# State-space layer of a hybrid decoder step: input rows centred early, two tiles regrouped by copies, a split input turn and two scans per step

## The chip, the cores and the metric

One Trainium2 chip, one of its cores. The metric is the device time of one execution in microseconds (us); lower is better. TensorE's granted clock has two levels, 1.2 and 2.4 GHz, which the profile shows as 0.5 and 1.0.

## The reference

One inference step of a four-layer decoder on 512 prompt rows and 8 sample rows of width 1024. The layers mix tokens by a gated recurrence, by sparse attention, by a complex diagonal state space (S5), and by the recurrence again; each mixer is followed by a squared-ReLU MLP, and every sub-layer ends in `x = LayerNorm(alpha * x + sublayer(x))`. What the change touches is the LayerNorm at the end of the second layer's MLP and the S5 mixer of the third:

```python
def layer_norm(x, g, b):
    mu = jnp.mean(xf, -1, keepdims=True)
    var = jnp.mean(jnp.square(xf - mu), -1, keepdims=True)
    return ((xf - mu) * lax.rsqrt(var + LN_EPS) * g + b).astype(x.dtype)
...
def s5_mixer(x, h0_re, h0_im, a_re, a_im, log_dt, b_re, b_im, c_re, c_im, d_skip, w_glu, b_glu):
    ...
    _, _, hr, hi = lax.associative_scan(combine, (a_l_re, a_l_im, bu_re, bu_im), axis=1)
    y = jnp.einsum('nlgp,gkp->nlgk', hr, c_re) - jnp.einsum('nlgp,gkp->nlgk', hi, c_im)
    y = y.reshape(n, l, D_MODEL) + d_skip * x
    g = jax.nn.gelu(y).astype(x.dtype)
    val, gate = jnp.split(g @ w_glu + b_glu, 2, axis=-1)
    out = val * jax.nn.sigmoid(gate)
```

## The kernel before

Activations lie features by rows: `x` holds 8 tiles (KT) of 128 features by 520 columns, 512 prompt and 8 sample. Each engine has its own instruction stream, written out by hand; semaphores tie them together, and the order in each stream is the order of the code. Weights come as 512 KB chunks over SyncE's DMA queue (two slots `raw`), ScalarE rounds a chunk to `wh`, and GpSimd, or in some stages VectorE (`low_of`), computes the rest `wl`; TensorE multiplies three products per chunk.

**Ahead of S5.** While TensorE runs the second matrix of the second layer's second MLP half (8 output tiles of two chunks each), VectorE does, per tile m: the discretised input and output matrices P and Q of S5 tile m (`products`, L1593), two `low_of`, the residual add (`residual`, L1371) and the row sum. Before tile 0 it clears the buffers that P and Q are built in (L1632, L1633). ScalarE squares the residual rows (`squares`, L714) and issues the stores of P and Q to memory; after the last tile it issues the loads of P, rotation table and Q of tile 0 (`load_first`, L827).

**The norm.** TensorE averages sums and squares over the features (`stats`, L2100); VectorE forms the variance, ScalarE takes Ln and Exp for the reciprocal deviation, and VectorE centres and scales row by row (`norm`, L1461: L1473 subtracts the mean, L1476 multiplies). ScalarE adds the shift (`shifted`, L781), once to `xp`, regrouped by position within blocks of four, and once to `x`.

**S5.** Prompt positions are taken in 128 blocks of 4. TensorE needs the inputs as `xr`, where the 4 positions of a block lie on 4 groups of 32 partitions. `xp` goes to memory and comes back in that order over SyncE's queue (`regroup_out`, `regroup_in`), first tiles 0 and 1, then 2 to 7 (GROUPS). Sample columns are copied by ScalarE (`new_samples`, `old_samples`). A step k of 8 is then: TensorE transposes P in two parts (`turn_inputs`, L2443; ScalarE copies each part to `ptr`, `p_turned`), `block_inputs` (L2454) into `mb`, `block_kernels` (L2468; ScalarE copies the result to `t0s`, `kernels_out`), and `outputs` (L2482). VectorE's `states` (L1878) turns the block inputs by the rotation table, scans with the decay (L1893), turns back and writes `hb`. ScalarE then does the gelu and SyncE's queue carries the result through memory into place (`store_y`, `bring_back`). TensorE's order in the loop is

```python
for k in range(KT):
    if k + 1 < KT:
        block_inputs(k + 1)
    if k < KT - 1:
        outputs(k)
    if k + 1 < KT:
        block_kernels(k + 1)
    if k + 2 < KT:
        turn_inputs(k + 2)
```

and then the gated linear layer begins with the tiles that are done (`lead`). `outputs(k)` waits for `hb` of step k and for `t0s`; `block_inputs(k+1)` waits for VectorE to have read `mb` of step k.

## Time and profile before

| what | value |
|---|---|
| three runs, median (lowest, highest) | 2906.78 us (2905.51, 2907.26) |
| the profiled execution | 2904.88 us, of which the span is 2903.2 us |
| mean granted clock | 0.979 |
| 1490 to 1524 us, last MLP matrix | PE busy 34.00 of 34, DVE 33.23, ACT 8.08, POOL 4.72 |
| 1524 to 1553 us, norm and entry | PE 9.26 of 29, DVE 22.66, ACT 15.01, clock 0.66 |
| 1568 to 1645 us, steps of S5 | PE 68.35 of 77, DVE 72.64, ACT 34.92, clock 0.98 |

PE is TensorE, DVE VectorE, ACT ScalarE, POOL GpSimd, SP SyncE. The share of busy time is an average over stages; the three windows show the stretch that the change touches, some 120 of 2903 us.

### The profile page before, as it was taken

To read this page: it belongs to the slowest core of one execution; us is meant where nothing else is said; L and a number is where in the kernel's file an instruction comes from. 1 tells how busy PE (TensorE), PEld (TensorE's weight loads), DVE (VectorE), ACT (ScalarE), POOL (GpSimd) and SP (SyncE) were. 2 spreads that over 40 slices of the span, in tenths; PEclk is the share of its full clock that TensorE was granted. 3 is DMA by queue.
4 is the path that set the end of the run, shared out by engine and by line. 5 is a ranking of instruction groups with operands and counts; after the bars stand their busy time and mean duration, and the time that the engine had idled before them with its cause. 6 is when DMAs were issued, how large, how long until landed. Compare 5 with 4: busy or idle time off the path is not lost.

```text
span 2903.2 us, 55354 instructions
## 1 busy us (share of the span) xinstructions
PE 2765.5 (95%) x22280; PEld 2688.5 (93%) x22280; DVE 1561.9 (54%) x2501; ACT 1066.7 (37%) x1727; POOL 940.2 (32%) x481
## 2 busy tenths in 40 slices
PE   7999899999999999999996898999999998999997
PEld 7999899999978899999995798999989998999997
DVE  5555474062336643788798647416255555570542
ACT  4555442122432334322225424212255555421222
POOL 1000444445433225444310255444520001544442
PEclk9999999999989999999998999999999999999998
DMA  4333223332233442334257422323333332232321
GB/s 158 100 103 97 70 82 92 94 88 93 82 129 117 161 142 63 110 102 138 75 205 238 129 74 87 94 89 92 91 104 90 104 104 68 76 101 93 94 87 66
DMA packets 129477, 303.47 MB, mean 105 GB/s; under 512 B 11570, under 2 KB 61362, under 8 KB 129178
## 3 DMA queue, kind: packets, MB, share of 16 engines
q1 hardware_dynamic: 75552, 226.72, 25.7%
q10 hardware_dynamic: 48346, 54.71, 5.8%
q0 software_dynamic: 5408, 19.66, 1.9%
q8 instruction: 119, 1.95, 0.3%
q14 instruction: 52, 0.43, 0.0%
HBM read 266.88 MB, written 36.79 MB: 105 GB/s over the span
## 4 chain that ended last, share of the span: by engine, by line
PE 41%; DVE 6%; ACT 2%; issue 2%; DMA 1%; POOL 1%; ACTq 0%; SPq 0%; DVEq 0%; POOLq 0%
PE lp L1974 11%; PE lp L1976 11%; PE lp L1975 11%; PE mb L2145 1%; DVE pqb L1479 1%; DVE pqb L1605 1%; DMA raw<-in_wstream 1%; DVE wl L1612 1%; PE mb L2464 1%; POOL wl L548 1%; PE lp L2477 1%; DVE lw L1433 0%; PE mb L2162 0%; DVE xl L1448 0%; PE lp L2494 0%
## 5 line engine op out<-in xcount | busy, mean ns | idle before, releaser
L1974 PE MATMUL lp<-xh,wh 128*128 128x260 f32 x3712 | 1076.1, 290 | 14.8 <-POOL wl L548 4.5
L548 POOL TENSOR_TENSOR wl<-raw,wh 128x1024 fp32r<-128x1024 f32 x307 | 766.5, 2499 | 904.7 <-ACT wh L698 518.1
L1976 PE MATMUL lp<-xh,wl 128*128 128x260 f32 x3712 | 1052.9, 284 | 0.0
L1975 PE MATMUL lp<-xl,wh 128*128 128x260 f32 x3712 | 1050.1, 283 | 0.0
L1974 PEld LDWEIGHTS lp<-xh,wh 128*128 128x128 f32 x3712 | 703.4, 189 | 35.1 <-issue 20.3
L1975 PEld LDWEIGHTS lp<-xl,wh 128*128 128x128 f32 x3712 | 703.1, 189 | 0.6
L1976 PEld LDWEIGHTS lp<-xh,wl 128*128 128x128 f32 x3712 | 702.6, 189 | 0.0
L1974 PE MATMUL lp<-hh,wh 128*128 128x260 f32 x2048 | 579.0, 283 | 0.0
L1976 PE MATMUL lp<-hh,wl 128*128 128x260 f32 x2048 | 578.7, 283 | 0.0
L1975 PE MATMUL lp<-hl,wh 128*128 128x260 f32 x2048 | 576.9, 282 | 0.0
L1974 PEld LDWEIGHTS lp<-hh,wh 128*128 128x128 f32 x2048 | 385.4, 188 | 0.1
L1976 PEld LDWEIGHTS lp<-hh,wl 128*128 128x128 f32 x2048 | 385.2, 188 | 0.0
L1975 PEld LDWEIGHTS lp<-hl,wh 128*128 128x128 f32 x2048 | 385.1, 188 | 0.1
L706 ACT ACTIVATE wh<-raw 128x1024 fp32r<-128x1024 f32 x216 | 227.7, 1055 | 279.7 <-PE lp L1976 123.4
L1937 DVE TENSOR_TENSOR hl<-lw,hh 128x520 f32 x128 | 298.1, 2329 | 15.8
L698 ACT ACTIVATE wh<-raw 128x1024 fp32r<-128x1024 f32 x173 | 182.4, 1056 | 269.3 <-PE lp L1976 208.9
L1309 ACT ACTIVATE lw<-lp 128x520 f32<-128x520 f32 x124 | 75.0, 605 | 441.2 <-PE lp L1976 427.7
L560 POOL TENSOR_TENSOR xl<-mixA,xh 128x520 fp32r<-128x520 f32 x16 | 21.2, 1352 | 612.9 <-DVE qk L1699 581.2
L1378 DVE SCALAR_TENSOR_TENSOR r<-x,lp 128x520 f32<-128x520 f32 x53 | 36.9, 696 | 333.9 <-PE lp L1976 308.1
L1935 DVE TENSOR_TENSOR lw<-lw 128x520 f32<-128x520 f32 x128 | 112.0, 875 | 183.5 <-ACT lw L1309 179.2
L569 POOL TENSOR_TENSOR lw<-lw 128x520 f32<-128x520 f32 x56 | 77.3, 1381 | 230.6 <-ACT lw L721 212.2
L2001 PE MATMUL lp<-xh,wh 128*128 128x260 f32 x352 | 103.0, 314 | 34.6 <-DMA lbp<-in_lbp 15.4
(373 smaller groups left out, 3455.0 us busy)
## 6 DMA issues: line engine op xcount, KB each, us to landing
raw<-in_wstream SPq DMA_DIRECT2D x389, 512.0 KB, 3.6
s<-in_s_in ACTq DMA_DIRECT2D x16, 512.0 KB, 4.7
vb<-hg_v ACTq DMA_DIRECT2D x16, 512.0 KB, 5.0
out_hg_s<-s ACTq DMA_DIRECT2D x16, 512.0 KB, 3.3
pg<-in_kpages POOLq DMA_DIRECT2D x16, 512.0 KB, 5.7
pg<-in_vpages POOLq DMA_DIRECT2D x16, 512.0 KB, 5.1
s_q<-pqb ACTq DMA_DIRECT2D x8, 640.0 KB, 6.8
qn<-s_q SPq DMA_DIRECT2D x7, 640.0 KB, 6.0
```

Of the source, the lines that this page charges most:

```text
L548: pool.tensor_tensor(wl[:, s, :], raw[:, r_, :], wh[:, s, :].bitcast(F32), ALU.subtract).then_inc(w_low, 1)
L569: pool.tensor_tensor(rsq, rsq, lw[:, 2 + m % 2, :], ALU.add).then_inc(sq_added, 1)
L698: act.activation(wh[:, s, :], raw[:, r_, :], ACT.Copy).then_inc(w_high, 1)
L706: act.activation(wh[:, n % SPL, :], raw[:, n % RAW, :], ACT.Copy).then_inc(w_high, 1)
L1309: act.activation(halves(lw[:, 6 + c % 2, :]), out_banks(T, half == 0 and i is first and c == 2), ACT.Relu).then_inc(tile_out, 1)
L1378: dve.scalar_tensor_tensor(halves(r[:, m, :]), halves(x[:, m, :]), ALPHA, src, ALU.mult, ALU.add).then_inc(tile_out, 1)
L1935: link.step(dve.tensor_tensor(hq, lw[:, 6 + c % 2, :], lw[:, 6 + c % 2, :], ALU.mult))
L1937: dve.tensor_tensor(lo, hq, hi.bitcast(F32), ALU.subtract).then_inc(h_ready, 1)
L1974: pe.matmul(bank(T, h), wh[:, slot, w], hi[:, k0 + k, t], start=first, stop=False)
L1975: pe.matmul(bank(T, h), wh[:, slot, w], lo[:, k0 + k, t], start=False, stop=False)
L1976: ins = pe.matmul(bank(T, h), wl[:, slot, w], hi[:, k0 + k, t], start=False, stop=last)
L2001: pe.matmul(out, wh[:, slot, w], xh[:, k, t], start=k == 0, stop=False)
```

## The change

- The clears of the buffers for P and Q move from VectorE to GpSimd (same sizes, two halves each); the clear of `t0s` moves to GpSimd too, and the diagonal `di` comes from memory instead of being built on VectorE.
- `load_first` only loads P of tile 0, ahead of the last `squares`; the other first loads are issued by SyncE.
- A new `norm_s5` copies the mean as soon as it is there, centres four rows before the deviation is known, in place in `r`, and the other four between the scalings. ScalarE squares the copied mean.
- Tiles 0 and 1 reach `xr` by copies of 32 partitions by 128 positions: of tile 0 eight on ScalarE and eight on GpSimd, of tile 1 sixteen on GpSimd, each waiting for the one before. Tiles 2 and 3 and then 4 to 7 go through memory. ScalarE's shifts of rows 2 to 7 lie further on in its stream, in and ahead of step 0.
- In `states` two scans of 512 stand for eight of 128, with a decay row that ScalarE writes (`decay_rows`; a zero stands at each start), and the copy of the old sample state into `hb` moves to ScalarE.
- In the loop the two parts of `turn_inputs` stand on either side of `outputs`.

```diff
...
...
-    t0s = rf[:, 3 * D:3 * D + NP_].rearrange("p (t n) -> p t n", n=P)
-    yg = rf[:, 3 * D + NP_:4 * D].rearrange("p (t b) -> p t b", b=NB)
+    t0s = rf[:, 0:NP_].rearrange("p (t n) -> p t n", n=P)
+    yg = rf[:, NP_:D].rearrange("p (t b) -> p t b", b=NB)
...
-    di = rf[0:32, 0:D].rearrange("p (t c) -> p t c", c=32)
+    di = cslot[0:32, 0:D].rearrange("p (t c) -> p t c", c=32)
...
+    def turned_block(k, t, q):
+        return (xr[32 * q:32 * q + 32, 4 * k + t, NS:NS + NB],
+                x[32 * t:32 * t + 32, k, 0:NP_].rearrange("p (b j) -> p j b", j=BLK)[:, BLK - 1 - q, :])
...
-    GROUPS = [slice(0, 2), slice(2, KT)]
+    COPIED = 2
+    GROUPS = [slice(COPIED, 4), slice(4, KT)]
...
+        sp.wait_ge(chunk_done, y5["c"])
+        load_rot_q(0)
+        load_p(1)
+        load_rot_q(1)
+        load_direct()
+        load_p(2)
         regroup_out(0)
         regroup_in(0)
-        load_p(1)
-        load_rot_q(1)
-        regroup_out(1)
-        load_p(2)
-        regroup_in(1)
+        load_p(3)
         for k in range(KT):
             store_y(k)
             if k + 2 < KT:
                 load_rot_q(k + 2)
             if k == 0:
-                load_p(3)
+                regroup_out(1)
             if k == KT - 1:
                 sp.wait_ge(*low_count(y5["c"] + AHEAD))
...
             bring_back(k)
+            if k == 0:
+                regroup_in(1)
             if k + 4 < KT:
                 load_p(k + 4)
...
+                pool.wait_ge(stats_ready, passes[ln])
+                pool.memset(decay2[:, :, :, 0:1], 0.0).then_inc(consts_set, 1)
+                x_done = 8 * passes[ln]
+                copied = Chain(pool, xr_copied)
+                pool.wait_ge(x_ready, x_done - KT + 1)
+                pool.wait_ge(consts_set, 13)
+                for t in (2, 3):
+                    for q in range(BLK):
+                        copied.step(pool.tensor_copy(*turned_block(0, t, q)))
+                pool.wait_ge(x_ready, x_done - KT + 2)
+                pool.memset(t0s, 0.0).then_inc(consts_set, 1)
+                pool.wait_ge(consts_set, 14)
+                for t in range(4):
+                    for q in range(BLK):
+                        copied.step(pool.tensor_copy(*turned_block(1, t, q)))
...
                     if feeds_s5(ln + 1):
+                        pool.wait_ge(chunk_done, c1)
+                        for k in range(2):
+                            pool.memset(p_built_in(k), 0.0).then_inc(consts_set, 1)
+                            pool.memset(q_built_in(k), 0.0).then_inc(consts_set, 1)
...
             act.preload_act_table_set("natural_log_exp_and_others")
-            act.wait_ge(stats_ready, passes[ln] + 1)
-            act.activation(halves(lw[:, 6, :]), mb[:, 0:2, 0:NH2], ACT.Square).then_inc(msq_ready, 1)
+            if feeds_s5(ln):
+                act.wait_ge(mean_ready, 2)
+                act.activation(lw[:, 6, :], mean, ACT.Square).then_inc(msq_ready, 1)
+            else:
+                act.wait_ge(stats_ready, passes[ln] + 1)
+                act.activation(halves(lw[:, 6, :]), mb[:, 0:2, 0:NH2], ACT.Square).then_inc(msq_ready, 1)
...
             if feeds_s5(ln):
+                shifted_row(y, 0)
+                shifted_row(y, 1)
+                act.wait_ge(x_ready, 8 * passes[ln] + 1)
+                for t in range(2):
+                    for q in range(BLK):
+                        out, src = turned_block(0, t, q)
+                        ins = act.activation(out, src, ACT.Copy)
+                ins.then_inc(xr_samples, 1)
+                new_samples(ln, slice(0, COPIED))
                 p_turned(0, 0)
-                shifted(xp, 0, xp_ready)
-                shifted(xp, 1, xp_ready)
-                shifted(x, 0, x_ready)
-                shifted(x, 1, x_ready)
-                for m in (2, 3):
-                    shifted(xp, m, xp_ready)
-                    shifted(x, m, x_ready)
                 p_turned(0, 1)
-                new_samples(ln, 0)
-                for m in range(4, KT):
-                    shifted(xp, m, xp_ready)
-                    shifted(x, m, x_ready)
                 return
...
+        def shifted_row(y, m):
+            ln = 2 * y["i"] + 1
+            row, shift = r[:, m, :], lnp[:, 3, y["i"], m:m + 1]
+            act.wait_ge(norm_ready, 8 * passes[ln] + m + 1)
+            if m >= COPIED:
+                act.activation(xp[:, m], row[:, 0:NP_].rearrange("p (b j) -> p j b", j=BLK), ACT.Identity, bias=shift
+                               ).then_inc(xp_ready, 1)
+            act.activation(x[:, m, :], row, ACT.Identity, bias=shift).then_inc(x_ready, 1)
...
+        def load_first(n):
             act.wait_ge(pq_stored[0], 32)
-            act.wait_ge(rot_stored[0], 16)
+            act.wait_ge(chunk_done, n + 1)
             act.dma_start(pn2[:, 0, :], p_dram[0]).then_inc(p_loaded[0], 16)
-            act.dma_start(rot2[:, 0, :], rot_dram[0]).then_inc(rot_loaded[0], 16)
-            act.dma_start(qn2[:, 0, :], q_dram[0]).then_inc(qr_loaded[0], 16)
...
             if y["kind"] == 2:
-                new_samples(2 * y["i"] - 1, 1)
-                old_samples()
-                p_turned(1, 0)
-                p_turned(1, 1)
+                before = plan[y["i"] - 1]
+                def decay_rows(k):
+                    if k >= 2:
+                        act.wait_ge(h_built, 3 * (k - 2) + 1)
+                    act.activation(decay2[:, k % 2, :, 1:NB], s5v[:, 12, 4 * k:4 * k + 4].unsqueeze(2).to_broadcast([P, 4, NB - 1]),
+                                   ACT.Copy).then_inc(decay_ready, 1)
...
+                    act.activation(hb[:, :, :, 0:NS], s5s[:, :, 4 * k:4 * k + 4, :], ACT.Copy).then_inc(t0_out, 1)
...
+                decay_rows(0)
+                shifted_row(before, 2)
+                shifted_row(before, 3)
+                p_turned(1, 0)
+                p_turned(1, 1)
+                new_samples(2 * before["i"] + 1, GROUPS[0])
+                old_samples(slice(0, 4))
                 for k in range(KT):
                     kernels_out(k)
+                    if k == 0:
+                        decay_rows(1)
+                        shifted_row(before, 4)
+                        shifted_row(before, 5)
+                    if k + 2 < KT:
+                        p_turned(k + 2, 0)
                     if k == KT - 1:
                         act.wait_ge(h_built, 3 * KT)
+                    if k == 2:
+                        for stored_ in pq_stored:
+                            act.wait_ge(stored_, 32 * (KT // 2))
                     if k >= 2:
                         split_out(k - 2)
                     if k == KT - 1:
                         high_at(c0 + AHEAD)
                     gelu(k)
                     if k + 2 < KT:
-                        p_turned(k + 2, 0)
                         p_turned(k + 2, 1)
+                        decay_rows(k + 2)
+                    if k == 0:
+                        shifted_row(before, 6)
+                        shifted_row(before, 7)
+                        new_samples(2 * before["i"] + 1, GROUPS[1])
+                        old_samples(GROUPS[1])
...
+                        if m == KT - 1 and feeds_s5(ln + 1):
+                            load_first(c1 + 2 * m)
                         if m < KT - 1 or not halved(ln + 1):
...
-            if feeds_s5(ln + 1):
-                load_first()
...
+        def norm_s5(ln, y):
+            dve.wait_ge(mean_ready, 1)
+            dve.tensor_copy(halves(mean), mb[:, 0:2, 0:NH2]).then_inc(mean_ready, 1)
+            dve.wait_ge(mean_ready, 2)
+            def centred(m):
+                link.mark(dve.tensor_tensor(r[:, m, :], r[:, m, :], mean, ALU.subtract))
+            def scaled(m):
+                gain = lnp[:, 2 * (ln % 2), y["i"], m:m + 1]
+                dve.scalar_tensor_tensor(r[:, m, :], r[:, m, :], gain, rstd, ALU.mult, ALU.mult).then_inc(norm_ready, 1)
+            centred(0)
+            centred(1)
+            dve.wait_ge(stats_ready, passes[ln] + 1)
+            dve.wait_ge(msq_ready, passes[ln] + 1)
+            dve.tensor_tensor(halves(rstd), mb[:, 2:4, 0:NH2], halves(lw[:, 6, :]), ALU.subtract).then_inc(var_ready, 1)
+            centred(2)
+            centred(3)
+            link.wait()
+            dve.wait_ge(rstd_ready, passes[ln] + 1)
+            for m in range(4):
+                scaled(m)
+                centred(m + 4)
+            link.wait()
+            for m in range(4, KT):
+                scaled(m)
         def norm(ln, y):
...
             if m == 0:
                 dve.wait_ge(chunk_done, c1)
-                link.mark(dve.memset(xhf[:, 0:2 * D], 0.0))
-                link.step(dve.memset(xlf[:, 0:5 * D // 2], 0.0))
+            if m < 2:
+                dve.wait_ge(consts_set, 7 + 2 * m)
...
-                mag4 = s5v[:, 12, :]
-                dve.memset(t0s, 0.0).then_inc(di_ready, 1)
-                dve.tensor_tensor(di, irep.unsqueeze(1).to_broadcast([32, S5T, 32]),
-                                  s5d[:].unsqueeze(2).to_broadcast([32, S5T, 32]), ALU.mult).then_inc(di_ready, 1)
-                dve.wait_ge(consts_set, 8)
+                dve.wait_ge(consts_set, 13)
...
-                m1, m2 = (sm[:, q, :].rearrange("p (t a b) -> p t a b", t=4, a=2) for q in range(2))
+                m1, m2 = (sm[:, q, :].rearrange("p (a t b) -> p t a b", t=4, a=2) for q in range(2))
...
-                    for t in range(4):
-                        decay = mag4[:, 4 * k + t:4 * k + t + 1].to_broadcast([P, NB])
-                        for a in range(2):
-                            link.mark(dve.tensor_tensor_scan(m2[:, t, a], decay, m1[:, t, a], 0.0, ALU.mult, ALU.add))
+                    dve.wait_ge(decay_ready, k + 1)
+                    rows = decay2[:, k % 2].rearrange("p t b -> p (t b)")
+                    for a in range(2):
+                        f = slice(a * D // 2, (a + 1) * D // 2)
+                        link.mark(dve.tensor_tensor_scan(sm[:, 1, f], rows, sm[:, 0, f], 0.0, ALU.mult, ALU.add))
                     link.wait()
...
                     if k:
                         dve.wait_ge(y_done, k)
-                    link.step(dve.tensor_copy(hb[:, :, :, 0:NS], s5s[:, :, 4 * k:4 * k + 4, :]))
...
-            means(0, r[:, KT - 1, :], False)
+            ins = means(0, r[:, KT - 1, :], False)
+            if feeds_s5(ln):
+                ins.then_inc(mean_ready, 1)
...
                     pe.wait_ge(pt_out, 2 * (k + 1))
-                    g = 0 if k < GROUPS[0].stop else 1
-                    pe.wait_ge(xr_loaded[g], 16 * BLK)
-                    pe.wait_ge(xr_samples, 4 * (g + 1))
+                    if k < COPIED:
+                        pe.wait_ge(xr_copied, (8, 24)[k])
+                        pe.wait_ge(xr_samples, 5)
...
-                turn_inputs(0)
+                turn_inputs(0, (0, 1))
                 block_inputs(0)
                 block_kernels(0)
-                turn_inputs(1)
+                turn_inputs(1, (0, 1))
                 for k in range(KT):
                     if k + 1 < KT:
                         block_inputs(k + 1)
+                    if k + 2 < KT:
+                        turn_inputs(k + 2, (0,))
                     if k < KT - 1:
                         outputs(k)
+                    if k + 2 < KT:
+                        turn_inputs(k + 2, (1,))
                     if k + 1 < KT:
                         block_kernels(k + 1)
-                    if k + 2 < KT:
-                        turn_inputs(k + 2)
...
```

## Rows read from the trace of the kernel before

**Rows 1.** Timeline of VectorE, last MLP matrix: start, duration (us), line, operation.
```profile
1437.21 1.76 DVE L1632 MEMSET pqb<- 128x2048 f32 x1 [0.73 <-DVE hl L1937]
...
1441.68 1.43 DVE L1479 TENSOR_TENSOR pqb<-apow,bslot 128x256 f32<-128x256 f32 x4
...
1506.69 0.69 DVE L1376 TENSOR_TENSOR r<-r,lp 128x520 f32<-128x520 f32 x1
...
1531.81 0.69 DVE L1376 TENSOR_TENSOR r<-r,lp 128x520 f32<-128x520 f32 x1
```

**Rows 2.** Timeline of TensorE: first and last product of that matrix, last average.
```profile
1433.45 0.28 PE L1974 MATMUL lp<-hh,wh 128*128 128x260 f32 x1
...
1525.18 0.28 PE L1976 MATMUL lp<-hh,wl 128*128 128x260 f32 x1
...
1534.44 1.94 PE L2104 MATMUL mb<-lw,ones_mean 128*128 128x260 f32 x4
```

**Rows 3.** Timeline of ScalarE and its queue: first load, table load.
```profile
1533.44 1.18 ACTq L831 DMA_DIRECT2D pn<-s_p  x1
...
1537.14 1.28 ACT L773 ACT_TABLE_LOAD   x1 [3.97 <-issue]
```

**Rows 4.** Timeline of VectorE, norm: first scaling, next centring.
```profile
1541.39 0.76 DVE L1476 SCALAR_TENSOR_TENSOR lw<-lw,lnp 128x520 f32<-128x520 f32 x1 [0.20 <-ACT lw L778]
1542.06 0.69 DVE L1473 TENSOR_TENSOR lw<-r,lw 128x520 f32<-128x520 f32 x1
```

**Rows 5.** Timeline of TensorE: the first block inputs and what ended its wait.
```profile
1553.06 3.96 PE L2464 MATMUL mb<-xr,bslot 128*128 128x136 f32 x16 [8.24 <-DMA xr<-s_xs]
```

**Rows 6.** Groups of ScalarE by line and form, 1525 to 1660: busy, mean ns.
```profile
L789 ACT ACTIVATE mixC<-lw,lnp 128x512 f32<-128x512 f32 x8 | 9.5, 1205 | 0.0
L842 ACT ACTIVATE bslot<-lp 128x512 f32<-128x512 f32 x16 | 9.5, 595 | 20.8 <-PE lp L2451 20.8
...
L789 ACT ACTIVATE x<-lw,lnp 128x520 f32<-128x520 f32 x8 | 5.6, 712 | 0.0
...
L1217 ACT ACTIVATE r<-lp 32x128 f32<-32x128 f32 x8 | 2.0, 251 | 1.7 <-PE lp L2479 1.7
```

**Rows 7.** Timeline of ScalarE in a step: copy for bd, the four copies of kernels_out.
```profile
1576.12 0.41 ACT L847 ACTIVATE s5v<-pn 128x256 f32<-128x256 f32 x1
1576.43 1.76 ACT L1217 ACTIVATE r<-lp 32x128 f32<-32x128 f32 x4
```

**Rows 8.** Timeline of VectorE in a step: its start, scans, copy, the next start.
```profile
1578.51 2.35 DVE L1876 TENSOR_TENSOR lw<-rot,mb 128x1024 f32<-128x1024 f32 x2 [0.17 <-PE mb L2464]
...
1582.22 2.63 DVE L1893 TENSOR_TENSOR_SCAN lw<-s5v,lw 128x128 f32<-128x128 f32 x8
...
1587.41 0.20 DVE L1899 COPY hb<-rslot 128x64 f32<-128x64 f32 x1
...
1589.12 2.35 DVE L1876 TENSOR_TENSOR lw<-rot,mb 128x1024 f32<-128x1024 f32 x2
```

**Rows 9.** Timeline of TensorE: outputs(1), kernels, transposes; start of the gated layer.
```profile
1578.34 0.47 PE L2492 MATMUL lp<-xr,r 128*128 128x136 f32 x2
...
1581.29 0.62 PE L2477 MATMUL lp<-qn,s5v 128*32 128x128 f32 x4
...
1584.20 0.66 PE L2451 MATMUL lp<-ident,pn 128*128 128x128 f32 x4
...
1639.32 0.39 PE L2001 MATMUL lp<-xh,wh 128*128 128x260 f32 x1
```

**Rows 10.** Windows, TensorE alone: length, busy, granted clock, DMA share, GB/s.
```profile
1529.00:1530.00 1.00, 0.00 (x0) 0.93 0.03 8
```

**Rows 11.** Groups of GpSimd by form, whole span: busy, mean ns.
```profile
L577 POOL MEMSET ones_mean<- 128x128 f32 x1 | 0.2, 204 | 0.3 <-POOLq L2700 0.3
```

**Rows 12.** Timelines of GpSimd and VectorE: two instructions that begin together.
```profile
1462.11 1.31 POOL L569 TENSOR_TENSOR lw<-lw 128x520 f32<-128x520 f32 x1 [9.07 <-ACT lw L721]
...
1462.12 2.37 DVE L1612 TENSOR_TENSOR wl<-raw,wh 128x1024 fp32r<-128x1024 f32 x1
```

More of the change, by code:

```diff
@@ L1225, in gelu @@
                         act.wait_ge(ys_stored, 16 * k)
[L1226 to L1227 removed]
+                    for g, ks in enumerate(GROUPS):
+                        if k == ks.start - 1:
+                            act.wait_ge(xs_stored, 16 * (g + 1))
                     act.activation(yg.rearrange("p (b t) n -> p b t n", t=2), src[:, :, :, NS:YW], ACT.Gelu_apprx_tanh
```

88 lines of the change are left out of this document (45 added, 43 removed).

## The prediction

> **What bounds the kernel now.** I read the windows first: TensorE is full almost everywhere except in the 120 us around the entry of S5, so only there can the change act. Then the timelines of each engine over that stretch, then the groups by form for the durations. Four things bound it in turn. In the last MLP matrix TensorE works from 1433.45 to 1525.46 [rows 2], 11.5 us for each of 8 tiles, and VectorE, without an idle gap, trails it: it begins with 4.47 us of clears [rows 1], and its last residual row is ready only at 1532.50, 7.0 us after TensorE's last product. Next the norm: ScalarE issues three loads before it can load its table, and the first scaled row begins at 1541.39 [rows 3, 4]. Then the inputs of tiles 0 and 1 go through memory; the first block inputs wait for that transfer until 1553.06 [rows 5]. Then the steps: VectorE needs 10.61 us per step [rows 8], TensorE's and ScalarE's alternation hardly less, as the start of outputs(1) at 1578.34 and of kernels and transposes behind it show [rows 9]. The gated layer starts at 1639.32 [rows 9]; from there on the order of work is unchanged, so I count to that row.
>
> **The clears.** GpSimd may begin them when the last chunk of the first matrix is done, 1433.45. A clear of 128 took 0.204 us [rows 11]; by that share the first 2304 elements take 3.7 us and end at 1437.1, before VectorE wants them at 1437.21, and the rest falls beside VectorE's work. So VectorE begins its products 4.47 us earlier. It can't get ahead of TensorE: tile 5 ends at 1433.45 + 6 x 11.5 = 1502.45, and VectorE's residual of tile 5, 1506.69 less 4.47, would be at 1502.22. From there its own work lasts 1531.81 - 1506.69 = 25.1 us: the last residual starts at 1527.6 and is done at 1528.3, 4.2 earlier. If the weights' arrival held VectorE back instead, this is worth nothing; that is the lower end.
>
> **The norm.** Before, the square and two stores' issues take 1532.50 to 1533.44, the loads' issues until 1537.14, and table load to first scaling another 4.25 [rows 3, 4]. Without the loads: 1528.3 + 0.94 + 4.25 = 1533.5. P of tile 0 is now issued before the square, while ScalarE waits for VectorE; the other loads go to SyncE, which has only weights ahead of them, and rotation and Q are wanted some 15 us later. The averages ended 3.88 us after the residual [rows 2], at the lower clock; that would be 1532.2, and variance, Ln and Exp at some 0.7 us each would push the first scaling to 1534.3. But the granted clock was still 0.93 in the slice 1529 to 1530 [rows 10], so I take 1533.6, 7.8 earlier. Centring lies in VectorE's wait and costs nothing; without that cover it is 0.69 a row.
>
> **The entry.** ScalarE: row 0 of x at 1533.6 + 0.76 + 0.71 = 1535.1, row 1 behind the second scaling (0.69 and 0.76 later) at 1536.5. Then eight copies of 32 x 128 with a stride. Contiguous, such a copy took 0.251; a strided row cost 1.205 against 0.712 [rows 6], 0.12 more per 128, so 0.37 each (bounds 0.25 and 0.5) and 3.0 in all. Four sample copies at 0.25, a copy of transposes 0.60, transposes at half clock 1.3 (0.66 at full [rows 9]), another 0.60: 1543.0. GpSimd meanwhile makes eight copies from 1535.1. Nothing in the trace is like them: the clear of 128 (0.204) bounds one from below, half a two-input row of 520 (1.31 [rows 12]) from above, 0.65; by the share of size that row gives 0.32, and I take 0.35. They meet VectorE's rows: where a GpSimd row and a VectorE row began together, VectorE's ended 1.06 after GpSimd's end [rows 12], so it had waited. If each copy alternates with a 0.7 us row, eight end at 1535.1 + 8 x 1.05 = 1543.5 (1538 without meeting, 1545.9 at 0.65). I take 1543.5 for the first block inputs, 9.5 earlier. The remaining nine rows are each 0.35 later, which delays only rows that ScalarE wants after 1545.
>
> The Trainium skill (SBUF — State Buffer, Who interferes with whom) says that a VectorE instruction with two SBUF inputs and a GpSimd instruction that reads SBUF exclude each other for their whole length, while one that only writes does not disturb. The colliding rows agree; by the rule the entry is at 1543.5, by no rule at all at 1543.0.
>
> **The first two steps, where most of that is lost.** Block inputs take 3.96 at the lower clock [rows 5], VectorE starts step 0 at 1547.6 and ends at 1557.6. ScalarE's stream up to there: kernels(0) 2.91 [rows 9], two transposes and copies 2.5, bd 0.41, eight sample copies 2.0, kernels_out 1.76 [rows 7], the state copy 0.25: 1557.3. But rows 2 to 7 now stand in this stream, each 1.205 + 0.712 [rows 6]. Rows 2 and 3 fall into ScalarE's wait for kernels(0). After step 0's kernels_out come a decay row (0.6, by the row of x), rows 4 and 5 (3.8), a copy 0.60, 1561.7 to 1562.3; TensorE's second transposes and kernels(1) until 1565.9 (table load and gelu beside them); bd and decay 1.0; rows 6 and 7, 3.8; eight sample copies 2.0; kernels_out and state copy 2.0: 1574.7. Behind this wait stand outputs(1), and so TensorE and then VectorE's step 3. So outputs(1) starts at 1574.7 instead of 1578.34, only 3.6 earlier. TensorE has then idled 6 us (its last work ends near 1568.6), and I expect the lower clock, as for the block inputs in [rows 5]: outputs 4.9 instead of 2.95. Then transposes 0.66, kernels 2.91, block inputs 2.0: VectorE's step 3 starts at 1585.3 against 1589.12, 3.8 earlier.
>
> **The steps after.** VectorE loses the copy (0.23 with its wait) and trades eight scans for two. The eight took 2.63 [rows 8], 0.33 each. If all of that went with the elements nothing would be saved; if all went with the instructions, 2.0. An element of a scan took 2.6 ns, one of a plain row 0.69 us / 520 = 1.3 ns [rows 4], so I take the element as costing twice a plain one: two scans of 512 at 2.3, 0.3 saved. 10.61 - 0.23 - 0.3 = 10.05 per step. The other alternation, from outputs(k) to outputs(k+1), is now 2.95 + 0.66 + 2.91 + 0.41 + 0.6 + 1.76 + 0.25 = 9.54, as the first transposes and their copy lie beside VectorE's step; before, both halves stood in it. So VectorE sets the pace. Step 3 begins at 1585.3, step 6 ends 4 x 10.05 later at 1625.5, outputs(6) and kernels(7) take 5.9: the gated layer starts at 1631.4 against 1639.32. The stretch from step 3 on shrinks by 4.1, of which 1.9 is what four old steps took above 4 x 10.61; I count it as gone because TensorE idles less per step.
>
> The Trainium skill (DVE: opcode table, instruction layouts, handler registers and perf-mode slots; Datapath and trigger behaviour) says the built-in scan runs at half throughput: 0.3 saved per step. At full throughput it would be 1.2, the other alternation would rule with 9.54, and the sum would be 2.0 lower.
>
> **Sum.** 3.8 + 4.1 = 7.9 us. The profiled execution took 2904.88, span 2903.2 and 1.7 around it: 2897.0. The median of the runs lies 1.9 above it: 2898.9. The measurement tells some 0.2%, 5.8 us, from no change.
>
> **Rivals.** (a) TensorE keeps its clock in outputs(1), or the scans are cheap: 2 us less each, 2895 to 2897. For it: the wait may be shorter if rows overlap. 0.20. (b) The steps keep the old pace, because ScalarE's longer stream or a falling clock takes VectorE's place: the 4.1 are lost, 2903.0. For it: 9.54 against 10.05 is a thin margin; against: TensorE's order has two waits fewer. 0.13. (c) VectorE's head start isn't there, as w_high or raw holds it: 4.2 lost, 2903.1. Against: the last low parts have slack of several us. 0.08. (d) GpSimd's copies between partition groups are slow, and the result is slower than before. With D per copy the 24th is done at 1535.1 + 8 x (D + 0.7) + 0.5 + 16 D = 1541.2 + 24 D. Block inputs(1) are wanted by 1555.6, so D up to 0.60 is free; some 7.4 us more disappear in VectorE's wait ahead of step 3; the gain of 7.9 is gone at D = 1.24, and at 1.6 the time is 2915.5. Nothing of this kind is in the trace; the nearest rows, 0.2 and 0.65, speak against it. 0.07. My forecast, 5.9 to 9.5 us faster (2897.3 to 2900.9): 0.52.
>
> Faster by over 0.2%: (a) and the forecast, 0.72. Within: (b) and (c), 0.21. Slower: 0.07. The range 2894.5 to 2903.5 reaches from (a) to (b) and (c).
>
> **What would show it.** Last residual near 1528, first scaling near 1534, first block inputs near 1543.5 and waiting for a copy, not a transfer; GpSimd's copies near 0.35; outputs(1) waiting for ScalarE near 1575 at the lower clock; steps of 10.05 with two scans near 1.15. The forecast is wrong if ScalarE's rows don't hold outputs(1), if steps stay at 10.6, or if block inputs(1) wait for GpSimd.

## The result, and the profile after

| | before | changed |
|---|---|---|
| five runs, median (lowest to highest) | 2906.78 (2905.51 to 2909.17) | 2893.26 (2889.11 to 2893.87) |
| profiled execution, its span | 2904.88, 2903.2 | 2893.26, 2891.6 |
| mean granted clock | 0.979 | 0.983 |

The ratio is 0.9952, with a 95% interval of 0.9938 to 0.9965: 13.5 us faster, where 7.9 were forecast. 2893.26 lies 1.2 us under the range of 2894.5 to 2903.5. The sign was right, the size was not.

First the stretch itself. Both traces are counted from the start of the last hidden tile (VectorE's `hl`), 1435.77 before and 1432.50 after. The change has hardly touched what lies ahead of it: one small load of constants is dropped far ahead, and GpSimd's clears begin 2.5 us before `hl`. But the second shows. Before, the cast in front of `hl` is

```profile
1435.22 0.43 DVE L1936 CAST hh<-lw 128x520 f32 x1 [0.15 <-DVE lw L1935]
```

and in the changed kernel it takes 0.80. So `hl` itself is 0.37 late there, and every gain over the kernel before that is counted from it below is 0.37 too large.

| start, us after `hl` | before | forecast | changed |
|---|---|---|---|
| last residual row | 96.0 | 91.8 | 91.65 |
| first scaling | 105.6 | 97.8 | 97.77 |
| first block inputs | 117.3 | 107.7 | 107.32 |
| outputs(1) | 142.6 | 138.9 | 138.43 |
| VectorE's step 3 | 153.35 | 149.5 | 149.43 |
| gated layer | 203.55 | 195.6 | 196.84 |

VectorE's timeline of the changed kernel has the head of this table, from that cast on. Columns are start, duration, engine, line, operation, and in brackets the idle time ahead and what ended it.

```profile
1431.58 0.80 DVE L2028 CAST hh<-lw 128x520 f32 x1 [0.15 <-DVE lw L2027]
1432.50 0.70 DVE L2029 TENSOR_TENSOR hl<-lw,hh 128x520 f32 x1
1433.51 1.43 DVE L1577 TENSOR_TENSOR pqb<-apow,bslot 128x256 f32<-128x256 f32 x4 [0.30 <-POOL pqb L713]
...
1524.15 0.69 DVE L1445 TENSOR_TENSOR r<-r,lp 128x520 f32<-128x520 f32 x1
...
1530.27 0.76 DVE L1541 SCALAR_TENSOR_TENSOR r<-r,lnp,lw 128x520 f32<-128x520 f32 x1 [0.33 <-ACT lw L817]
1530.95 0.69 DVE L1537 TENSOR_TENSOR r<-r,lw 128x520 f32<-128x520 f32 x1
1531.56 0.75 DVE L1541 SCALAR_TENSOR_TENSOR r<-r,lnp,lw 128x520 f32<-128x520 f32 x1
1532.23 0.90 DVE L1537 TENSOR_TENSOR r<-r,lw 128x520 f32<-128x520 f32 x1
1533.06 0.90 DVE L1541 SCALAR_TENSOR_TENSOR r<-r,lnp,lw 128x520 f32<-128x520 f32 x1
```

The clears of [rows 1] are gone, and the products wait 0.30 for GpSimd's instead. The five rows from 1532.23 on take 0.90 each instead of 0.69 or 0.76: GpSimd now copies beside them, as its timeline shows.

```profile
1430.03 0.96 POOL L713 MEMSET pqb<- 128x1024 f32 x1 [1.51 <-PE lp L2068]
1430.92 1.17 POOL L714 MEMSET pqb<- 128x1280 f32 x1
...
1531.86 6.49 POOL L668 COPY xr<-x 32x128 f32<-32x128 f32 x8 [4.77 <-ACT x L852]
...
1539.00 8.31 POOL L674 COPY xr<-x 32x128 f32<-32x128 f32 x16
```

Eight copies beside VectorE's rows take 0.81 each, sixteen later ones 0.52. The eight end at 1538.35, before they are needed: the block inputs wait for ScalarE's copy of the transposes, not for GpSimd and no longer for a transfer as in [rows 5]. TensorE's timeline, with outputs(1) and the gated layer:

```profile
1539.82 3.99 PE L2564 MATMUL mb<-xr,bslot 128*128 128x136 f32 x16 [0.75 <-ACT bslot L882]
...
1570.93 0.82 PE L2592 MATMUL lp<-xr,r 128*128 128x136 f32 x2 [6.13 <-ACT hb L1263]
1571.54 1.11 PE L2594 MATMUL lp<-hb,qn 128*128 128x136 f32 x4
...
1629.34 0.39 PE L2093 MATMUL lp<-xh,wh 128*128 128x260 f32 x1
```

Outputs(1) waits 6.13 us for ScalarE, as forecast, and then runs at the lower clock (1.11 for four products, 0.63 in later steps): 5.5 us in all. The steps, on VectorE:

```profile
1581.93 2.35 DVE L1968 TENSOR_TENSOR lw<-rot,mb 128x1024 f32<-128x1024 f32 x2 [3.90 <-PE mb L2564]
1584.20 0.21 DVE L1978 TENSOR_TENSOR rslot<-rslot,mb 128x64 f32<-128x64 f32 x1
1584.34 0.69 DVE L1980 TENSOR_TENSOR lw<-lw 128x512 f32<-128x512 f32 x1
1584.94 2.04 DVE L1981 TENSOR_TENSOR lw<-lw 128x512 f32<-128x512 f32 x1
1587.01 2.34 DVE L1986 TENSOR_TENSOR_SCAN lw<-lw 128x512 f32<-128x512 f32 x2
...
1593.31 2.35 DVE L1968 TENSOR_TENSOR lw<-rot,mb 128x1024 f32<-128x1024 f32 x2
...
1603.34 2.35 DVE L1968 TENSOR_TENSOR lw<-rot,mb 128x1024 f32<-128x1024 f32 x2
```

A step is 10.03 us where [rows 8] show 10.61, and two scans take 2.34 (forecast 2.3). Of the steps from step 3 on only step 3 itself takes longer, 11.38: L1981 lasts 2.04 instead of 0.68. So the stretch shrank by 6.7 us in this pair of traces, 1.2 less than forecast. The rest of the 11.6 us between the two spans lies elsewhere: `hl` itself starts 3.3 earlier, and from the gated layer to the end it is 1262.3 instead of 1263.9. Nothing was changed there but the dropped load. That is what the experiments had to explain first.

### The profile page after: what moved, and what is told of

It is laid out like the page before. It is cut to its first block, busy times and chain, and to the rows that moved or that the text cites. A ratio compares the mean times of both kernels' runs of the same rounds, so it can differ in the third digit from the quotient of the medians.

```text
span 2891.6 us, 55373 instructions
## 1 busy us (share of the span) xinstructions
PE 2755.2 (95%) x22280; PEld 2680.9 (93%) x22280; DVE 1554.7 (54%) x2441; ACT 1075.6 (37%) x1757; POOL 960.6 (33%) x511
## 4 chain that ended last, share of the span: by engine, by line
PE 41%; DVE 5%; ACT 3%; issue 2%; POOL 1%; DMA 1%; ACTq 0%; DVEq 0%; SPq 0%; POOLq 0%
PE lp L2066 12%; PE lp L2068 12%; PE lp L2067 12%; PE mb L2239 1%; DMA raw<-in_wstream 1%; DVE wl L1709 1%; DVE pqb L1577 1%; PE lp L2577 1%; DVE pqb L1702 1%; POOL wl L564 1%; DVE lw L1502 0%; PE mb L2256 0%; DVE xl L1517 0%; PE lp L2594 0%; DVE lw L1505 0%
## 5 line engine op out<-in xcount | busy, mean ns | idle before, releaser
L2029 DVE TENSOR_TENSOR hl<-lw,hh 128x520 f32 x128 | 295.5, 2308 | 16.5 <-DVE hh L2028 1.2
```

The costliest lines, as they stand in the source:

```text
L2029: dve.tensor_tensor(lo, hq, hi.bitcast(F32), ALU.subtract).then_inc(h_ready, 1)
```

## The experiments

Each ran 6 to 12 times beside the kernel before on the same chip (e1 to e4, e5 to e8 and e9 to e12 on one chip each). "Stretch" is the time from `hl` to the gated layer in its profiled execution. The ratio is not the quotient of the two medians; where both point to different sizes, as in e7 and e8, its interval says how little the whole times can tell.

| run | median | median of before | ratio (95%) | `hl` starts | stretch | behind it |
|---|---|---|---|---|---|---|
| e1 before again | 2906.28 | 2906.06 | 0.9996 (0.9979 to 1.0012) | 1433.54 | 206.57 | 1262.3 |
| e2 clears only | 2905.31 | 2906.06 | 0.9999 (0.9981 to 1.0017) | 1430.80 | 199.26 | 1264.0 |
| e3 old turns | 2906.05 | 2906.06 | 1.0005 (0.9983 to 1.0027) | 1432.37 | 205.03 | 1262.4 |
| e4 late rows | 2900.37 | 2906.06 | 0.9978 (0.9960 to 0.9996) | 1441.88 | 198.72 | 1261.9 |
| e5 changed again | 2897.37 | 2906.15 | 0.9972 (0.9950 to 0.9994) | 1436.69 | 197.26 | 1262.5 |
| e6 eight scans | 2900.14 | 2906.15 | 0.9978 (0.9954 to 1.0002) | 1435.00 | 197.97 | 1267.2 |
| e7 loads back | 2902.95 | 2906.15 | 1.0005 (0.9981 to 1.0029) | 1435.79 | 198.44 | 1264.6 |
| e8 three groups | 2897.71 | 2906.15 | 0.9991 (0.9965 to 1.0016) | 1434.02 | 193.53 | 1264.7 |
| e9 changed, third | 2896.31 | 2906.70 | 0.9968 (0.9949 to 0.9987) | 1431.11 | 197.26 | 1262.3 |
| e10 split aside | 2900.93 | 2906.70 | 0.9972 (0.9953 to 0.9990) | 1438.66 | 196.53 | 1264.0 |
| e11 early rotation | 2890.18 | 2906.70 | 0.9939 (0.9918 to 0.9961) | 1430.85 | 190.87 | 1267.4 |
| e12 both | 2893.74 | 2906.70 | 0.9947 (0.9922 to 0.9972) | 1437.69 | 192.45 | 1263.9 |

**Chance or change: e1, e5, e9.** No edit: the kernel before once more, the changed one twice.

> The kernel before once more, unchanged, to see what an execution varies by. In the changed kernel's trace the last hidden tile of the second layer (VectorE's hl) starts at 1432.50 instead of 1435.77, ahead of everything that the change touches, and 1.6 us more go behind the start of the gated layer. Theory A (chance): how long the lower clock lasts in TensorE's short gaps differs between executions; then this trace shows the same rows at times that differ from the first trace by 1 to 4 us in steps at those gaps, and the median stays within 2 us of 2906.8. Theory B (it belongs to the program that was built): hl starts at 1435.8 within 0.5, the gated layer at 1639.3 within 0.7, median 2906.8.

> The changed kernel once more, unchanged. Stages of the two traces so far, from the last hidden tile to the gated layer: 203.55 and 206.57 us before, 196.84 changed; ahead of the last hidden tile 1430.8 to 1441.9 in six executions, whatever the kernel; behind the gated layer 1261.9 to 1264.0. Theory A (the change is worth what its own stretch shows, the rest of the 13.5 us was chance): stretch 196.8 within 1, all around it scattered as in the others, and over many runs 7 to 10 us faster than before (ratio 0.9966 to 0.9976). Theory B (the change also shortens what lies around it): hl at or below 1433, tail at or below 1262.5, and again 13 us faster (0.9955).

> The changed kernel for the third time. Its first five runs had a granted clock of 0.983 to 0.986 and a median 13.5 us under before; its next twelve, with clocks of 0.979 to 0.983 (before: 0.976 to 0.984), 8.8 us. Theory A (the stretch is worth 7 to 10, the rest of the first difference was the clock that those executions happened to get): again 6 to 10 us under before, stretch from the last hidden tile to the gated layer 196.8 to 197.3. Theory B: 12 to 15 us.

Theory A, chance, held. `hl` started anywhere from 1430.8 to 1441.9 in fourteen profiled executions, 1432.50, 1436.69 and 1431.11 in three of the same changed kernel. The two later sets of twelve runs put it 8.8 and 10.4 us under before (by the ratios 8.1 and 9.3), not 13.5. Its stretch came out at 196.84, 197.26 and 197.26, that of before at 203.55 and 206.57: 7.9 between the means. That this meets the forecast to the tenth is luck, for the two traces of before lie 3.0 apart. The difference is TensorE's clock in two places. In the second trace outputs(0) took 4.7 us instead of 3.0, at a granted clock of 0.63, and block inputs(3) took 3.57 instead of 2.12, at 0.56. TensorE's timeline in e1 has an ordinary group and then that one:

```profile
1575.87 2.12 PE L2464 MATMUL mb<-xr,bslot 128*128 128x136 f32 x16 [0.69 <-ACT bslot L842]
...
1586.41 3.57 PE L2464 MATMUL mb<-xr,bslot 128*128 128x136 f32 x16 [0.69 <-ACT bslot L842]
```

The first trace of before has one such group too (block inputs(4), 3.60), the second has another (block inputs(7), 3.50); the three traces of the changed kernel have none from step 3 on.

Where do executions of one program drift apart? The windows of two executions of the changed kernel over two places far ahead of the stretch show it; the columns are length, busy time of PE, PEld, DVE, ACT and POOL, granted clock, DMA share, GB/s. First the third set, then the second:

```profile
316.00:332.00 16.00, 15.73 (x138) 15.52 (x136) 7.58 (x20) 3.65 (x11) 7.48 (x6) 1.00 0.11 34
770.00:800.00 30.00, 26.14 (x203) 24.89 (x202) 12.45 (x21) 14.63 (x25) 16.29 (x13) 1.00 0.38 116
```

```profile
316.00:332.00 16.00, 15.74 (x129) 15.52 (x128) 7.57 (x20) 3.83 (x12) 7.18 (x6) 0.94 0.09 34
770.00:800.00 30.00, 27.39 (x191) 26.42 (x191) 11.65 (x23) 14.23 (x25) 16.30 (x13) 0.89 0.32 95
```

The same work, at full clock in the one and partly at the lower one in the other: 129 products on record instead of 138 in the first window. By `hl` the two are 5.6 us apart. Over 106 executions of the kernel before (2892.6 to 2935.2 us) time and mean clock go together with a correlation of -0.96, 2.5 us per 0.001. The first five of the changed kernel had 0.983 to 0.986, the next 24 had 0.975 to 0.987 with a mean of 0.9813: 0.003 more clock, some 6 to 7 us. That fits the excess of 13.5 over 7.9; why those five had it, no run shows.

**The clears alone: e2.**

```diff
+                        pool.wait_ge(chunk_done, c1)
+                        for k in range(2):
+                            pool.memset(p_built_in(k), 0.0).then_inc(consts_set, 1)
+                            pool.memset(q_built_in(k), 0.0).then_inc(consts_set, 1)
...
-                link.mark(dve.memset(xhf[:, 0:2 * D], 0.0))
-                link.step(dve.memset(xlf[:, 0:5 * D // 2], 0.0))
```

> The kernel before with only the clears for P and Q moved to GpSimd. By the prediction VectorE's products start 4.5 us earlier, the last residual 4.2 earlier, and since all behind it follows, the gated layer starts 4.2 earlier after the last hidden tile (199.3 instead of 203.6 us): 0.9985 of before. Rival: VectorE's head start is held again by the weights or by TensorE's end, 0 to 1.5 us. Second rival: the step at which the inputs from memory arrive does not move with VectorE, 0.

After `hl` the last residual came at 91.67, first scaling at 101.21, block inputs at 112.90, gated layer at 199.26: 4.4, 4.4, 4.4 and 4.3 less than the first trace of before, which has the same steps; without the cast's 0.37 it is 4.0. That cast takes 0.80 here and in every other kernel with GpSimd's clears, and 0.43 in both traces of before, so the clears hold it up. The head start is shown in the trace. In the median only 0.8 of it is seen; the interval (down to 5.5 us faster) holds both 4.3 and nothing, so the runs don't settle it.

**The split of the turns undone: e3.**

```diff
-                    if k + 2 < KT:
-                        turn_inputs(k + 2, (0,))
                     if k < KT - 1:
                         outputs(k)
-                    if k + 2 < KT:
-                        turn_inputs(k + 2, (1,))
                     if k + 1 < KT:
                         block_kernels(k + 1)
+                    if k + 2 < KT:
+                        turn_inputs(k + 2, (0, 1))
```

(ScalarE's two copies stand together again in the same way.)

> The changed kernel with both parts of the input turn behind the kernels again, in TensorE's and ScalarE's order, as before. The prediction's reckoning: the alternation from outputs to outputs is 9.54 with the split, and 0.66 plus 0.6 more without it, so 10.5 to 10.8 and above VectorE's 10.05; steps of 10.5 and some 3 us lost over six steps against the changed kernel, so 10 us faster than before. Rival: VectorE sets the pace either way, steps stay at 10.05 and nothing is lost (13 us faster than before).

Both fell. Steps take 11.33 us, the stretch is 205.03, within the two traces of before (203.55 and 206.57), and nothing is left of the gain. TensorE's timeline shows the waits of a step:

```profile
1597.52 0.50 PE L2591 MATMUL lp<-xr,r 128*128 128x136 f32 x2 [0.64 <-ACT hb L1263]
...
1604.75 0.66 PE L2544 MATMUL lp<-ident,pn 128*128 128x128 f32 x4 [0.69 <-ACT bslot L882]
...
1606.09 2.12 PE L2563 MATMUL mb<-xr,bslot 128*128 128x136 f32 x16 [0.69 <-ACT bslot L882]
...
1608.85 0.50 PE L2591 MATMUL lp<-xr,r 128*128 128x136 f32 x2 [0.64 <-ACT hb L1263]
```

Two waits for a copy of transposes, one for the copy of the sample state. Behind the second copy ScalarE works without a gap until outputs can start:

```profile
1605.44 0.60 ACT L882 ACTIVATE bslot<-lp 128x512 f32<-128x512 f32 x1 [0.75 <-PE lp L2544]
1605.93 0.41 ACT L887 ACTIVATE s5v<-pn 128x256 f32<-128x256 f32 x1
1606.24 0.62 ACT L1250 ACTIVATE lw<-s5v 128x508 f32<-128x508 f32 x1
1606.76 1.76 ACT L1261 ACTIVATE r<-lp 32x128 f32<-32x128 f32 x4
1608.54 0.26 ACT L1263 ACTIVATE hb<-rslot 128x64 f32<-128x64 f32 x1
```

The old alternation of TensorE and ScalarE is outputs, kernels, twice a transpose and its copy, the copy for bd and the four copies of kernels_out: 2.95 + 2.91 + 0.66 + 0.6 + 0.66 + 0.6 + 0.41 + 1.76 = 10.55 by [rows 6, 7, 9], hardly less than VectorE's 10.61. The decay row (0.52 from start to start) and the state copy (0.26) come on top of it: 11.33. What was taken from VectorE went onto a chain that was just as long, and only the split turn made room for it.

**Eight scans: e6.**

```diff
-                    for a in range(2):
-                        f = slice(a * D // 2, (a + 1) * D // 2)
-                        link.mark(dve.tensor_tensor_scan(sm[:, 1, f], rows, sm[:, 0, f], 0.0, ALU.mult, ALU.add))
+                    for t in range(4):
+                        for a in range(2):
+                            link.mark(dve.tensor_tensor_scan(m2[:, t, a], decay2[:, k % 2, t], m1[:, t, a], 0.0, ALU.mult, ALU.add))
```

> The changed kernel with eight scans of 128 per step instead of two of 512, from the same decay rows. By the prediction eight take 2.63 and two 2.3 us, so VectorE's step grows from 10.05 to 10.35 and the stretch from the last hidden tile to the gated layer from 196.8 to some 199. Rival (cheap elements): each step grows by 1.2 or more. Second rival: TensorE's and ScalarE's alternation sets the pace, nothing changes.

Steps of 10.31, where 10.35 were expected, with eight scans at 2.63; VectorE does set the pace.

```profile
1599.79 2.63 DVE L1986 TENSOR_TENSOR_SCAN lw<-lw 128x128 f32<-128x128 f32 x8
```

The stretch is 197.97 and not 199, only 0.7 to 1.1 longer: the wait ahead of step 3 takes up what steps 0 to 2 lose, and step 3 starts 149.40 after `hl`, as in the changed kernel.

The Trainium skill (DVE: opcode table, instruction layouts, handler registers and perf-mode slots; Datapath and trigger behaviour) has the built-in scan at half throughput. The trace agrees: 1.17 us for 512 elements, where a plain operation of that size takes 0.69.

**The loads back on ScalarE: e7.**

```diff
-            act.wait_ge(chunk_done, n + 1)
+            act.wait_ge(rot_stored[0], 16)
             act.dma_start(pn2[:, 0, :], p_dram[0]).then_inc(p_loaded[0], 16)
+            act.dma_start(rot2[:, 0, :], rot_dram[0]).then_inc(rot_loaded[0], 16)
+            act.dma_start(qn2[:, 0, :], q_dram[0]).then_inc(qr_loaded[0], 16)
```

(Called behind the last square again; SyncE's load of tile 0 goes.)

> The changed kernel with the first three loads (P, rotation and Q of tile 0) issued by ScalarE again behind its last square and ahead of its table load. By the prediction the first scaling comes 3.4 to 3.7 us later after the last hidden tile (101.3 instead of 97.8), as most of the norm's gain is these issues, and the block inputs with it. Rival: it is the early centring and the copied mean that give the gain; then less than 1 us is lost. From the block inputs on, part of the loss is absorbed by VectorE's wait ahead of step 3, as ScalarE's rows move too: 2 to 3.5 us at the gated layer.

First scaling at 101.20 after `hl`, block inputs at 110.75: both 3.43 later. ScalarE's timeline has the reason in one row, the idle time ahead of its table load (0.21 in the changed kernel):

```profile
1532.71 1.28 ACT L807 ACT_TABLE_LOAD   x1 [3.91 <-issue]
```

So the norm's gain is these issues, and not the early centring. At the gated layer 1.2 to 1.6 of it is left (198.44), less than the 2 to 3.5 expected; VectorE's wait ahead of step 3 takes the rest.

**Rows 6 and 7 later: e4, and three groups: e8.**

```diff
-                    if k == 0:
-                        shifted_row(before, 6)
-                        shifted_row(before, 7)
-                        new_samples(2 * before["i"] + 1, GROUPS[1])
-                        old_samples(GROUPS[1])
...
+                    if k == 1:
+                        shifted_row(before, 6)
+                        shifted_row(before, 7)
+                    if k == 2:
+                        new_samples(2 * before["i"] + 1, GROUPS[1])
+                        old_samples(GROUPS[1])
```

(In e4 SyncE regroups tiles 4 to 7 at k = 1. In e8 `GROUPS` is 2 to 3, 4 to 5, 6 to 7, the second at k = 0 and the third at k = 1.)

> The changed kernel with ScalarE's rows 6 and 7 (3.8 us) behind the kernels of step 1, their samples (2.0) behind those of step 2, and tiles 4 to 7 regrouped one step later. If ScalarE's rows hold outputs(1), as the prediction has it, outputs(1) starts 5.7 us earlier after the start of step 0 (11.3 instead of 17.0), at or near the full clock, 2.9 instead of 5.5 us, VectorE's step 3 starts some 6.5 us earlier, and the kernel is 18 to 20 us faster than before instead of 13.5. Rival: VectorE or the transfers of tiles 4 to 7 or of the rotation table hold the next steps instead, and of the 6.5 us less than 2 are kept.

> As the late rows, but tiles 4 and 5 go through memory where 4 to 7 went in the changed kernel, and 6 and 7 one step later, so that no step waits for the long transfer of four tiles, which with late rows held step 4 for 6 us. Outputs(1) then start early and steps go on at 10.0: from the last hidden tile to the gated layer 188 to 190 us instead of 196.8, some 15 to 16 us less than before in that stretch. Rival: the split of the transfers or GpSimd's and VectorE's collision costs what is won, 193 or more.

The expectation of e4 names step 0, but its 11.3 and 17.0 count from step 1's start. In e4 outputs(1) started 10.45 after that, 6.3 earlier, with a wait of 0.48 instead of 6.13 and at full clock:

```profile
1573.90 0.50 PE L2593 MATMUL lp<-xr,r 128*128 128x136 f32 x2 [0.48 <-ACT hb L1263]
1574.23 0.63 PE L2595 MATMUL lp<-hb,qn 128*128 128x136 f32 x4
```

Step 3 came 30.4 after step 0 instead of 38.0. That ScalarE's late rows hold outputs(1), and that the clock in outputs(1) falls with the wait, is shown. The gain was then given back, as the rival had it (the median is 5.7 us under before, not 18 to 20): step 4 began 17.3 us after step 3. The long transfer of four tiles went out at 1579.83 and could only be fetched again at 1589.87, as SyncE's queue shows:

```profile
1579.83 0.45 SPq L448 DMA_DIRECT2D s_xs<-mixC  x1
...
1589.87 1.90 SPq L458 DMA_DIRECT2D xr<-s_xs  x4
```

TensorE began the block inputs at 1596.97. With three groups (e8) that is gone, but the stretch is 193.5, not 188 to 190: steps 2, 3 and 4 wait 1.00, 1.66 and 1.75 us for rotation tables, and TensorE waits 3.85 for P of tile 4, queued on SyncE behind the regrouping. Step 4's start on VectorE, and that wait on TensorE:

```profile
1591.52 2.35 DVE L1969 TENSOR_TENSOR lw<-rot,mb 128x1024 f32<-128x1024 f32 x2 [1.75 <-DMA rot<-s_rot]
```

```profile
1589.56 0.66 PE L2546 MATMUL lp<-ident,pn 128*128 128x128 f32 x4 [3.85 <-DMA pn<-s_p]
```

**GpSimd's split aside: e10, another order of the queue: e11, and both: e12.**

```diff
                     pool.wait_ge(xh_ready, n0 + k + 1)
+                    if k < 3:
+                        pool.wait_ge(h_built, 3 * (k + 4))
```

For e11, from e8, SyncE's loop (`load_rot` waits for VectorE's `h_built` of step k, `load_q` for the gelu as before):

```diff
         for k in range(KT):
+            if k + 2 < KT:
+                load_rot(k + 2)
             store_y(k)
             if k + 2 < KT:
-                load_rot_q(k + 2)
+                load_q(k + 2)
+            if k in (1, 2):
+                regroup_in(k)
             if k < 2:
                 regroup_out(k + 1)
+            if k + 4 < KT:
+                load_p(k + 4)
...
             bring_back(k)
-            if k < 2:
-                regroup_in(k + 1)
-            if k + 4 < KT:
-                load_p(k + 4)
```

> The changed kernel; GpSimd's split of the first three regrouped tiles (xl) waits until VectorE has ended a step, so that it runs beside the turn that reads the block inputs from PSUM. In the changed kernel one split began beside two VectorE operations with both inputs in SBUF, and one of them took 2.04 instead of 0.68 us. If the two exclude each other, step 3 takes 10.0 instead of 11.4 and the gated layer starts 1.3 us earlier after step 3 (46.1 instead of 47.4 us from step 3's start). Rival: the long operation has another cause, such as a late row, and stays; 47.4.

> The three groups, with SyncE's queue put in another order: the rotation table of step k+2 is loaded when VectorE has turned step k back, instead of behind the gelu of step k; P of tile k+4 and the way back of the regrouped tiles stand ahead of the results' way back. With three groups steps 2, 3 and 4 waited 1.0, 1.7 and 1.8 us for a rotation table and TensorE 3.9 us for P of tile 4. If these were all, steps go at 10.0 from step 0 on and the stretch from the last hidden tile to the gated layer is 188 to 190 us (193.5 with three groups, 196.8 in the changed kernel), and the kernel 14 to 16 us faster than before. Rival: behind these waits ScalarE's stream holds the steps anyway, 192 or more.

> The kernel with the earlier rotation table and, added to it, GpSimd's first three splits put beside the turns from PSUM. Another 0 to 1.4 us less than with the earlier table alone: 187 to 189 us for the stretch, 15 to 17 us faster than before. Rival: the splits move VectorE nothing there, as steps 3 and 4 wait for something else; same as the earlier table alone.

What L1981 waited for in the changed kernel, on GpSimd's timeline:

```profile
1584.36 2.07 POOL L681 TENSOR_TENSOR xl<-mixC,xh 128x520 fp32r<-128x520 f32 x1 [37.05 <-ACT xh L1286]
1593.64 1.54 POOL L681 TENSOR_TENSOR xl<-mixC,xh 128x520 fp32r<-128x520 f32 x1 [7.22 <-ACT xh L1286]
```

The first split met VectorE's operations with both inputs in SBUF; the second ran beside the turn from PSUM (1593.31, 2.35) and neither lost a thing. With the split aside (e10) step 3 takes 10.02, so the collision is shown. But the sum was not: 48.5 from step 3 to the gated layer, more than the rival's 47.4. Two splits now ran back to back into step 6, which took 12.01. On GpSimd, and on VectorE:

```profile
1617.01 3.07 POOL L683 TENSOR_TENSOR xl<-mixC,xh 128x520 fp32r<-128x520 f32 x2 [8.45 <-DVE s5f L1997]
1627.26 1.58 POOL L683 TENSOR_TENSOR xl<-mixC,xh 128x520 fp32r<-128x520 f32 x1 [7.18 <-ACT xh L1288]
```

```profile
1619.17 1.45 DVE L1982 TENSOR_TENSOR lw<-lw 128x512 f32<-128x512 f32 x1
...
1627.49 1.39 DVE L1997 COPY s5f<-hb 128x8 f32<-128x8 f32 x1
```

The loss moved from one step to another, at its end onto a copy of 128 x 8 (1.39 instead of 0.17). The Trainium skill (SBUF — State Buffer, Who interferes with whom) says that a VectorE instruction with two SBUF inputs and a GpSimd instruction that reads SBUF shut each other out, and that one with a single SBUF input, outside the two-port modes, does not. L1981 and the turn from PSUM agree. The small copy has one SBUF input and waited all the same; which mode it ran in, no row shows.

With the queue in another order (e11) the steps are 10.24, 10.17, 10.02, 12.60, 10.01, 10.40 and 10.02, the stretch 190.87, and the median of six runs 16.5 us under before (0.9939), clear of the noise. Against the changed kernel its stretch is 6.0 to 6.4 shorter; in the whole time the two intervals still overlap (0.9918 to 0.9961 and, in e9, 0.9949 to 0.9987). It missed 188 to 190 by the same collision in step 3, on the scans and on the small copy:

```profile
1576.45 3.64 DVE L2001 TENSOR_TENSOR_SCAN lw<-lw 128x512 f32<-128x512 f32 x2
...
1583.97 1.44 DVE L2010 COPY s5f<-hb 128x8 f32<-128x8 f32 x1
```

That is 1.30 and 1.27 above the usual 2.34 and 0.17. e12 took nothing off: 192.45, its steps 3 and 6 at 11.65 and 12.02. In step 3 the splits are out of the way, but VectorE then waits 1.54 us for a rotation table; in step 6 two splits run back to back as in e10. The expectation that the splits could be put aside for nothing fell in both.

## Why the prediction was right or wrong

**The step that failed is the sum, in the term that it put at nothing: the time outside the stretch.** The prediction took all ahead of the last MLP matrix as fixed and counted only to the gated layer, as the order of work behind it is unchanged. In the first pair of traces these parts came out 4.9 us shorter (3.3 ahead, 1.6 behind), with nothing changed in them but one dropped load, against 6.7 in the stretch. Executions of this program move by more than that where no edit was made: the start of `hl` lies 5.6 us apart in two of the same changed kernel. The range took in the unknown costs of the edits and nothing for this scatter, though the prediction itself put what a measurement can tell at 5.8 us. The level of 2906.8 held in every set; it is the five runs of the changed kernel that were lucky, by a clock 0.003 higher, and what gave it to them stays open. In the later sets the changed kernel's medians are 2897.37 and 2896.31, inside the range and 1.5 to 2.6 under the forecast.

**A term was missing in the steps.** The 4.1 us from step 3 on came out at 2.8 (47.4 in each trace of the changed kernel, against 50.2): GpSimd's split met VectorE once, 1.36. The prediction had priced this kind of collision for the rows of the norm, by [rows 12], but not here, where the work moves relative to GpSimd's. In the first trace of before the splits happened to fall beside the turns from PSUM or into VectorE's wait. The 1.9 that the prediction counted as gone, because TensorE would idle less, did go: most of it was the block inputs at the lower clock, 3.60 instead of 2.12. It also let the clears cost VectorE nothing; the cast lost 0.37 to them.

**What held.** The head start of 4.2 (e2: 4.4, or 4.0 without the cast), the norm's further 3.6 (e7: 3.43, and from the issues alone), the entry through copies (block inputs 107.3 after `hl` for 107.7; no run undoes the copies alone), ScalarE's late rows in front of outputs(1) and the clock there (5.5 us where 4.9 were forecast; e4), step 3 within 0.1 us against the first trace of before, steps of 10.03 for 10.05.

**Right in its end, wrong on the way.** GpSimd's copies were taken at 0.35 each and 1.05 with a row, and their end, 1543.5, set the block inputs; they took 0.52 and 0.81 and ended 1.5 us before the block inputs, which waited for ScalarE, forecast 0.5 us earlier. The two scans were put at 2.3 by counting an element at twice a plain one's 1.3 ns; for 1,024 elements that product is 2.7 and would save nothing. 2.3 was a choice between the bounds, and 2.34 bears out the choice, not the sum. The alternation of 9.54 leaves out the decay row (0.52) and counts a copy of transposes (0.6) that lies beside the kernels; the two nearly cancel, and ScalarE's state copy ends some 0.5 us before VectorE's `hb`. Without the split turn the copy counts again, and it is 11.33, above the 10.5 to 10.8 of e3's expectation, which had left out the decay row. Of the rivals (a) fell on both counts, the clock fell and the scans were not cheap; (b) fell in the changed kernel, whose steps took 10.03, though what it feared appears in e3; (c) and (d) fell.

## What to carry to other kernels

Count a small gain from the last instruction ahead of the change to the first one behind it, in more than one execution of either kernel, and check that where you count from is indeed untouched: there 7 us stand out from the 3 between two executions of before, in the whole time they drown in the clock. Before an engine is relieved, see whether the chain that takes the work over is as long; here two scans and a copy off VectorE were worth nothing until the turn was split. A semaphore that moves one engine's work moves its collisions too: look where they land next.

## What the runs showed of the hardware

One program's time scattered from 2892.6 to 2935.2 us, in step with the mean granted clock (0.968 to 0.984). A copy of 32 partitions by 128 strided elements to other partitions took GpSimd 0.81 us beside VectorE's rows of the norm and 0.52 after them, ScalarE 0.44 (eight in 3.50). Regrouping four tiles through memory (e4) took 10.0 us from the issue of the store to that of the load, and 7.1 more until TensorE used them. VectorE's cast of 128 x 520 took 0.80 instead of 0.43 beside GpSimd's clears, which only write (e2). VectorE's copy of 128 x 8, with one SBUF input, waited too beside GpSimd's split: 1.44 and 1.39 instead of 0.17 (e11, e10).
